# Encoder layer with 32 experts: the first expert's rows from a one-hot matmul, and the spare tables made in eight pieces

## The edit

The rows of expert 0 are no longer gathered. VectorE makes a one-hot table of expert 0's slots for each token tile, TensorE multiplies it with the normed tiles in eight matmuls, and ScalarE and VectorE copy the result to `xg`. GpSimd starts its gathers at expert 1, and SyncE no longer waits for a gather. ScalarE makes three high parts before the rows instead of two, and VectorE splits the rows before it makes the second low part. The spare tables, the gates and the last gates, made behind experts 1, 3 and 4 before, are cut into eight pieces behind experts 6 to 13, with the matmuls of the spare rows behind expert 10 and the loads of the last norm's parameters at a later request. The loads of the residual now share one semaphore, which VectorE waits for once, in full.

```diff
-                self.gathered = [put(f"gathered{i}", 8 * NE) for i in range(2)]
+                self.on_chip = 1 if first is None else 0
+                self.gathered = [put("gathered0", 8 * NE - 16), put("gathered1", 8 * NE)]
...
-            fetch(0)
-            fetch(1)
+            for e in range(begun, 2):
+                fetch(e)
...
             def turn_x(e):
                 wait(pe, S.xlo_done, e)
-                wait(pe, S.gathered[e % 2], 16 * (e // 2) + 16)
+                if e == 0 and S.on_chip:
+                    pe.wait_ge(first_copied, 2)
+                else:
+                    wait(pe, S.gathered[e % 2], 16 * (e // 2 + 1 - (S.on_chip if e % 2 == 0 else 0)))
...
-            high(0)
-            high(1)
+            for u in range(NSPLIT):
+                high(u)
...
-                high(4 * e + 2)
+                if 4 * e + 2 >= NSPLIT:
+                    high(4 * e + 2)
                 high(4 * e + 3)
...
             if begun < 1:
                 low(0)
-            low(1)
+                low(1)
+            x_low(0)
+            if begun == 1:
+                low(1)
             if ahead is not None:
                 ahead()
-            x_low(0)
...
-                    sp.dma_start(h2[:, t, :], v["h_dram"][t * P:(t + 1) * P, :]).then_inc(h_in[t], 16)
+                    sp.dma_start(h2[:, t, :], v["h_dram"][t * P:(t + 1) * P, :]).then_inc(h_in, 16)
...
                 first_weights(sp, (4, 6, 10))
-                wait(sp, S.gathered[0], 16)
 
                 def between(q):
-                    if q == 6 * 8:
+                    if q == 6 * 18:
...
+                pe.wait_ge(place_done, 1)
+                pe.wait_ge(h2_ready, NT)
+                for t in range(NT):
+                    for c in range(2):
+                        last = pe.matmul(gb[0][c * SLOTS:(c + 1) * SLOTS, :], first_one[:, t, :], h2[:, t, c * 512:c * 512 + 512],
+                                         start=(t == 0), stop=(t == NT - 1))
+                last.then_inc(first_rows, 1)
                 pe.wait_ge(table_done, 1)
...
-                    if e == 2:
+                    if e == 10:
                         pe.wait_ge(spare_done, 1)
...
+                    act.wait_ge(first_rows, 1)
+                    act.activation(xg[:, 0, 0:512], gb[0][0:SLOTS, :], ACT.Copy).then_inc(first_copied, 1)
...
                 for t in range(NT):
-                    dve.wait_ge(h_in[t], 16)
+                    if t == 0:
+                        dve.wait_ge(h_in, 16 * NT)
...
-                shifted(NT - 1)
                 dve.wait_ge(pos_done, 1)
                 pos = cp[:, 0:TE].rearrange("p (t e) -> p t e", t=NT)
+                chain.link(dve.scalar_tensor_tensor(first_at, pos[:, :, 0], 1.0, mask[:, :, 0], ALU.add, ALU.mult))
+                dve.scalar_tensor_tensor(first_one, bc(cn("count"), 1, NT), 1.0, bc(first_at, 2, SLOTS),
+                                         ALU.add, ALU.is_equal).then_inc(place_done, 1)
+                shifted(NT - 1)
...
                 wait(dve, S.hi_done, 1)
-                dve.wait_ge(turn_copied, 2 * NT)
                 dve.tensor_tensor(wlo[:, 0, :], raw[:, 0, :], whi[:, 0, :].bitcast(F32), ALU.subtract).then_inc(S.lo_done.sem, 1)
+                dve.wait_ge(first_rows, 1)
+                dve.tensor_copy(xg[:, 0, 512:DM], gb[0][SLOTS:P, :]).then_inc(first_copied, 1)
                 dve.wait_ge(rows_summed, 1)
...
                 def between(e):
-                    if e == 1:
-                        spare_rows()
-                    if e == 3:
-                        spare_experts()
-                    if e == 4:
-                        last_gates()
+                    if 6 <= e < 14:
+                        (spare_counts, spare_places, spare_blocks, spare_tables, spare_experts, token_gates, spare_slots, last_gates)[e - 6]()
...
-                for i in range(2):
-                    pool.memset(xg[:, i, :], 0.0).then_inc(zeroed, 1)
-                pool.wait_ge(zeroed, 2)
+                pool.memset(xg[:, 1, :], 0.0).then_inc(zeroed, 1)
+                pool.wait_ge(zeroed, 1)
...
-                pool_program(pool, S, NE, 0, NE - 2, 2)
+                pool_program(pool, S, NE, 0, NE - 2, 2, 1)
```

More of the change, by code:

```diff
@@ L1709, in back @@
         gf, bf, scratch = lng, lnb, cst[:, free_at:free_at + 2 * DM]
-        sel, rank, mask, earlier, m23, table, place_one = carve(
-            small_a, TE, TE, TE, 5 * NE, NE, 2 * NT * 2 * NE, 2 * NT * SLOTS)
+        sel, rank, mask, earlier, m23, table, place_one, first_at, first_one = carve(
+            small_a, TE, TE, TE, 5 * NE, NE, 2 * NT * 2 * NE, 2 * NT * SLOTS, NT, NT * SLOTS)
+        first_one = first_one.rearrange("p (t s) -> p t s", t=NT)
         gw_col, bw_col = carve(place_one, KT * NE, KT * NE)
@@ L1781, in back @@
         S2 = Signals(S)
-        kept_in, wo_in, h_in = [sem(f"kept_in{i}") for i in range(KT // 2)], [sem(f"wo_in{i}") for i in range(2)], [sem(f"h_in{i}") for i in range(NT)]
+        kept_in, wo_in, h_in = [sem(f"kept_in{i}") for i in range(KT // 2)], [sem(f"wo_in{i}") for i in range(2)], sem("h_in")
         ln_in, col_in, h2_out, last_out = sem("ln2_in"), sem("ln2_col_in"), sem("h2_out"), sem("h2_last_out")
@@ L1794, in back @@
         zeroed = sem("moe_zeroed")
+        first_rows, first_copied = sem("moe_first_rows"), sem("moe_first_copied")
         y_in = [sem(f"y_in{t}") for t in range(NT)]
@@ L1835, in sync_program, with pool_program @@
                     between(q)
-        def pool_program(pool, S, count, first, stores, rows=0):
+        def pool_program(pool, S, count, first, stores, rows=0, begun=0):
             def fetch(e):
@@ L2201, in _ @@
                     if i % NT == 0:
-                        pe.wait_ge(place_done, i // NT + 1)
+                        pe.wait_ge(place_done, 1 + i // NT + 1)
                     pe.matmul(cp[0:SLOTS, AT_ROWS:AT_ROWS + 2 * NE], place_one[:, i, :],
@@ L2359, in scaled @@
                 def scaled(t):
-                    chain.add(dve.scalar_tensor_tensor(h2[:, t, :], h2[:, t, :], mv[:, t, 0:1], lng, ALU.subtract, ALU.mult))
+                    return dve.scalar_tensor_tensor(h2[:, t, :], h2[:, t, :], mv[:, t, 0:1], lng, ALU.subtract, ALU.mult)
                 def shifted(t):
@@ L2386, in _ @@
                     dve.wait_ge(turned, 2 * t + 2)
-                    scaled(t)
+                    chain.add(scaled(t))
                     if t < NT - 1:
@@ L2464, in _, with spare_counts @@
                 wait(dve, S.hi_done, 1)
-                dve.wait_ge(turn_copied, 2 * NT)
                 dve.tensor_tensor(wlo[:, 0, :], raw[:, 0, :], whi[:, 0, :].bitcast(F32), ALU.subtract).then_inc(S.lo_done.sem, 1)
+                dve.wait_ge(first_rows, 1)
+                dve.tensor_copy(xg[:, 0, 512:DM], gb[0][SLOTS:P, :]).then_inc(first_copied, 1)
                 dve.wait_ge(rows_summed, 1)
                 dve.tensor_scalar(rows_in[:, 0:NE], cp[0:SLOTS, AT_ROWS:AT_ROWS + NE], float(FAR), None, ALU.add).then_inc(rows_done, 1)
-                def spare_rows():
-                    blocks = SEQ // SLOTS - 1
+                blocks = SEQ // SLOTS - 1
+                def spare_counts():
                     chain.add(dve.tensor_tensor(more_e, bc(cp[:, TE:TE + NE], 2, blocks), bc(cn("steps"), 1, NE), ALU.is_gt))
@@ L2478, in spare_rows, with spare_places @@
                     chain.link(dve.tensor_tensor_scan(extra[:, 1, :], extra[:, 3, :], extra[:, 0, :], 0.0, ALU.mult, ALU.add))
+                def spare_places():
                     chain.add(dve.tensor_tensor(extra[:, 2, :], extra[:, 1, :], extra[:, 0, :], ALU.subtract))
@@ L2481, in spare_rows, with spare_blocks @@
                     chain.add(dve.tensor_tensor(spare_one, bc(whose[:, 1, :], 2, SLOTS), bc(cn("count"), 1, 2 * NT), ALU.is_equal))
+                def spare_blocks():
                     chain.link(dve.tensor_tensor(at_expert, ki, bc(extra[:, 2, :], 1, 2 * NT), ALU.mult))
@@ L2485, in spare_rows, with spare_tables @@
                     chain.link(dve.scalar_tensor_tensor(whose[:, 2, :], whose[:, 0, :], 1.0, whose[:, 2, :], ALU.min, ALU.mult))
+                def spare_tables():
                     for c in range(2):
@@ L2501, in spare_experts, with token_gates @@
                     chain.link(dve.tensor_copy(flag[:, :], eov))
+                def token_gates():
                     for k in range(2):
@@ L2508, in spare_experts, with spare_slots @@
                     chain.link(dve.scalar_tensor_tensor(gate_tok[:, :, :], sk[:, 0:2, :], 1.0 / ALPHA, bc(sk[:, 3, :], 1, 2), ALU.mult, ALU.mult))
+                def spare_slots():
                     dve.wait_ge(spare_summed, 1)
```

## What the kernel has to compute

```python
def layer(h):
    h = layer_norm(alpha * h + hybrid_mixer(h), ln_mix_g, ln_mix_b)        # "h2" in the kernel
    ffn = moe_ffn(h, router_w, router_b, w1, w3, w2)
    return layer_norm(alpha * h + ffn, ln_ffn_g, ln_ffn_b)

def moe_ffn(h, router_w, router_b, w1, w3, w2):
    scores = sigmoid(h @ router_w)
    # one of 8 groups of 4 experts per token, then the best 2 experts inside it
    expert, gate = route(h, router_w, router_b)
    # for each expert e, with the rows x of the tokens that chose it:
    #   y = (silu(x @ w1[e]) * (x @ w3[e])) @ w2[e]
    # out[token] += gate * y
```

## Where the time went without the edit

| what | value |
|---|---|
| median of three runs | 1255.78 us |
| profiled execution, its own time | 1252.94 us |
| its span in the trace | 1251.1 us |
| granted TensorE clock, mean | 0.959 |
| busy: PE, DVE, ACT, POOL | 1114.5, 785.5, 600.4, 233.8 us |
| weight requests `wraw<-in_moe_w` | 96 of 2048 KB, 24.6 us from issue to landing |
| share of the final chain by DMA of weights | 24% |

### Its profile

The page is one execution under the profiler, slowest core; times in us unless marked ns, Lnnn a source line. Parts: engine busy times, 40 slices in busy tenths (PEclk is TensorE's granted clock), DMA queues, the critical chain, the costliest instruction groups (busy, mean ns, idle before and its releaser), DMA issues.

```text
span 1251.1 us, 15586 instructions
## 1 busy us (share of the span) xinstructions
PE 1114.5 (89%) x6050; PEld 804.0 (64%) x6050; DVE 785.5 (63%) x1001; ACT 600.4 (48%) x783; POOL 233.8 (19%) x178
## 2 busy tenths in 40 slices
PE   5999999989999999989999499998898888888874
PEld 4788866776767677767578356655565555555542
DVE  6678762675354544533565698976666777666766
ACT  7353435555423324223222366765555566665643
POOL 1000080013413313220000101222222222222100
PEclk9999999999999999999999599999989999989997
DMA  7323421135221212310764699999999999999971
GB/s 257 102 68 102 137 86 48 35 95 193 59 72 56 85 43 68 85 43 34 282 233 196 265 355 406 407 404 405 407 409 407 409 408 414 410 402 414 410 325 69
DMA packets 84352, 284.74 MB, mean 228 GB/s; under 512 B 7368, under 2 KB 57160, under 8 KB 71344
## 3 DMA queue, kind: packets, MB, share of 16 engines
q1 hardware_dynamic: 79168, 274.93, 57.5%
q0 software_dynamic: 4960, 8.22, 1.9%
q10 hardware_dynamic: 144, 0.52, 0.1%
HBM read 269.13 MB, written 22.56 MB: 233 GB/s over the span
## 4 chain that ended last, share of the span: by engine, by line
DMA 26%; PE 13%; DVE 7%; ACT 3%; issue 3%; POOLq 0%; SPq 0%; DVEq 0%; ACTq 0%
DMA wraw<-in_moe_w 24%; DVE wlo L2015 3%; PE hb L2153 3%; ACT whi L1957 2%; PE yb L1922 2%; PE hb L1894 2%; PE hb L2135 2%; PE hb L1895 2%; PE yb L2153 1%; DVE xs L2019 1%; DVE s L2025 1%; DMA y_dram<-ys,rows_out 1%; DMA wraw<-y_dram 1%; PE tx L2173 1%; PE yb L2135 1%
## 5 line engine op out<-in xcount | busy, mean ns | idle before, releaser
L2015 DVE TENSOR_TENSOR wlo<-wraw,whi 128x2048 fp32r<-128x2048 f32 x127 | 287.3, 2286 | 117.7 <-ACT whi L1957 117.6
L1957 ACT ACTIVATE whi<-wraw 128x2048 fp32r<-128x2048 f32 x128 | 241.7, 1909 | 145.1 <-DMA wraw<-in_moe_w 128.8
L1894 PE MATMUL hb<-whi,xs 128*128 128x512 f32 x512 | 222.3, 434 | 48.4 <-DVE wlo L2015 46.2
L1895 PE MATMUL hb<-wlo,xs 128*128 128x512 f32 x512 | 210.4, 411 | 0.0
L1894 PEld LDWEIGHTS hb<-whi,xs 128*128 128x128 f32 x512 | 102.2, 200 | 104.9 <-DVE wlo L2015 67.0
L1256 PE MATMUL fill_ps<-h_part,gws 128*128 128x512 f32 x576 | 159.9, 418 | 0.3 <-DVE gws L1501 0.3
L1922 PE MATMUL yb<-wraw,act_t 128*64 128x512 f32 x512 | 119.9, 611 | 8.3 <-issue 2.9
L370 PE MATMUL pj<-h_part,wsplit 128*128 128x512 f32 x528 | 126.2, 398 | 0.0
L1256 PEld LDWEIGHTS fill_ps<-h_part,gws 128*128 128x128 f32 x576 | 105.1, 192 | 27.5 <-issue 5.8
L370 PEld LDWEIGHTS pj<-h_part,wsplit 128*128 128x128 f32 x528 | 99.0, 188 | 24.6 <-issue 3.4
L1895 PEld LDWEIGHTS hb<-wlo,xs 128*128 128x128 f32 x512 | 102.2, 200 | 18.8
(11 more groups left out here) (424 smaller groups left out, 1709.3 us busy)
## 6 DMA issues: line engine op xcount, KB each, us to landing
wraw<-in_moe_w SPq DMA_DIRECT2D x96, 2048.0 KB, 24.6
h<-in_w_in SPq DMA_DIRECT2D x24, 512.0 KB, 4.6
kTok<-in_w_in SPq DMA_DIRECT2D x6, 1024.0 KB, 5.4
vTok<-in_w_in SPq DMA_DIRECT2D x6, 1024.0 KB, 5.5
h<-in_w_in SPq DMA_DIRECT2D x4, 1024.0 KB, 5.3
h<-in_w_branch SPq DMA_DIRECT2D x16, 256.0 KB, 2.8
y_dram<-state SPq DMA_DIRECT2D x8, 512.0 KB, 6.3
kept_dram<-h SPq DMA_DIRECT2D x16, 256.0 KB, 2.1
```

The lines of the kernel that those rows point to most:

```text
L1894: pe.matmul(bank[:, :], lhs, whi[:, u % NSPLIT, cols], start=(half == 0 and kk == 0), stop=False)
L1895: last = pe.matmul(bank[:, :], lhs, wlo[:, u % NSPLIT, cols], start=False, stop=(half == 1 and kk == 3))
L1957: act.activation(whi[:, u % NSPLIT, :], raw[:, room, :], ACT.Copy).then_inc(S.hi_done.sem, 1)
L2015: dve.tensor_tensor(wlo[:, u % NSPLIT, :], raw[:, room, :], whi[:, u % NSPLIT, :].bitcast(F32), ALU.subtract).then_inc(S.lo_done.sem, 1)
```

## Measured

The kernel needs nearly the same time, 0.34% less.

The changed kernel takes 1250.86 us (median of 20 runs, 1245.79 to 1254.66) against 1255.42 us for the kernel before (20 runs, 1249.24 to 1259.14). The ratio is 0.9966 with a 95% interval of 0.9953 to 0.998, so it is faster by about 4.3 us (0.34% of 1255.42), inside the band of 0.5%.

The account below looks back on a forecast made before the run. Mixer and router bind until about 700 us, the load queue from about 720 to 1220 us. A queue full 2 us earlier plus about 1.5 us of closed holes gives 3.5 to 4 us: 1252 us, 8 in 10 between 1247 and 1256.5.

Parts of the forecast that it names:

- The load queue binds from about 720 us, and only its idle time counts.: Weight loads, about 720 to 1220 us: 5.1 us per 2048 KB; removed idle queue time near 700 to 750 us moves the end.
- The second refill, not the first, closes the queue's idle time.: Weight queue: fourth low part at about 716 us, just as the first refill ends; from there full 2 us earlier.
- The first refill comes 3.9 us later than before.: Weight ring: second low part follows the rows' own split, so the first refill starts at about 711.2 instead of 707.35 us.
- The first product of the first expert starts 1.3 us earlier.: TensorE, after one-hot product (7.2 us), row numbers (1.7 us) and 2.7 us more: first product at 708.7 instead of 710.04 us.
- The fourth low part, and with it the second refill, comes 2 us earlier.: Splitting of the first expert's weights: fourth low part ends at about 716 instead of 718.1 us.
- The third high part, made ahead, helps the fourth low part.: Splitting of the first expert's weights: the third high part no longer waits; fourth low part at about 716 us.
- Moving the spare tables closes 1.5 us of later holes.: Load queue holes, as at 748 to 752 us: tables moved behind expert 6, where DVE has 30% free, close about 1.5 us.
- 3.5 to 4 us in all, 1252 us.: Whole kernel: queue full 2 us earlier plus about 1.5 us of later holes; faster by over 0.5% given 0.22.
- the start: Load queue where the experts begin: full 2 us earlier, from about 716 us, when the first refill ends.
- The feared way to the other side: Half-clock one-hot product delays the fourth low part to 720 us or later, pieces delay refills: 1259 us; slower by over 0.5%: 0.06.

Follow-up runs that it names:

- the first pair of times: Changed kernel, 1250.9 us (20 runs), against the changed kernel with the spare tables put back behind experts 1, 3 and 4, 1247.1 us (6 runs).

## Review

### Why the prediction was right in size and wrong in its parts

The main cause of the gain is the rows of the first expert made on the chip: they let the second refill of the weight ring be asked for 4.8 us earlier, and the load queue, which sets the end of the kernel from there on, is full that much sooner. (A refill is SyncE's request for the next 2 MB of weights. The second one waits for the fourth low part, VectorE's half of the splitting of the first expert's weights.) Counted from ScalarE's sigmoid of the router's scores, the request came at 24.6 to 25.6 us in all five traces of kernels with the one-hot rows and at 29.8 to 30.6 us in all four without. From the sigmoid to the end these took 556.4 to 559.3 us (mean 558.0) and 562.6 to 563.4 us (mean 563.0). The 5.0 us between these means match the 5.1 us between the mean requests (25.0 and 30.1 us). In the changed kernel with only the spare tables put back, two traces took 557.9 and 557.8 us from the sigmoid, though the times of that kernel scatter: ratios of 0.9928 and 0.998 to the kernel before, on two occasions. All five kernels with the one-hot rows also have the new order of high and low parts; what the order alone is worth was not measured.

What was forecast, step by step:

- *The load queue binds from about 720 us, and only its idle time counts.* Right. In the last 300 us of weights both kernels move 409 to 410 GB/s. Outside of the first 200 us behind the sigmoid nothing changed.
- *The second refill, not the first, closes the queue's idle time.* Right, as far as one trace shows it. With the second low part made ahead of the copy of the rows, the first refill was asked for 5.7 us earlier than in the change. The queue ran dry in front of the second (112 GB/s for 4 us), and the time from sigmoid to end, 558.7 us, lay among those of the others. In that trace TensorE also waited 2.2 us for the gather of the next expert's rows, which ran beside the early refill.
- *The first refill comes 3.9 us later than before.* Wrong size; 20.7 against 19.3 us behind the sigmoid is 1.4 us later, as the rows were ready sooner than forecast.
- *The first product of the first expert starts 1.3 us earlier.* Wrong size; it was 3.3 us (18.6 against 21.9 us behind the sigmoid). The start of the one-hot product was forecast to 0.1 us (9.0 us behind the sigmoid). Its length was set at 7.2 us, as if TensorE stayed at half clock; it took 6.1 us, since the granted clock, 0.50 until 705 us, was 0.98 at 705 to 706 us. The matmuls of the row numbers behind it, set at their old 1.7 us, took 0.9 us.
- *The fourth low part, and with it the second refill, comes 2 us earlier.* Wrong size, and the step that missed most: it came 4.8 us earlier (25.23 instead of 30.05 us behind the sigmoid). The 3.3 us above are one part. The other 1.5 us lie between first product and request, 8.1 us before and 6.6 us after: the first eight products now run at full clock instead of half (2.2 against 3.9 us). This part was left out of the sum. That it is the clock is read from the rows (one product took 0.43 us before and 0.23 us after) and not from a run that changes it alone: the two kernels made to isolate it, with unused matmuls during the gather, lost the clock again before or at the first product and showed nothing of it. In one trace of the one-hot rows in which the clock fell during these products, the distance was 7.1 us.
- *The third high part, made ahead, helps the fourth low part.* No effect to be seen: before, the fourth high part (ScalarE's half of the splitting) waited 2.9 us for the first eight products, not for the third high part, and after it waits 3.05 us for them.
- *Moving the spare tables closes 1.5 us of later holes.* Open. In the traces the holes do close in part (410 instead of 396 GB/s in the 20 us where they lay), but the tables moved alone left the time from sigmoid to end at 562.9 against 563.0 us, with a ratio of 0.9983 (0.9966 to 1.0). Side by side the changed kernel was 3.5 us faster than the one with the tables put back, and in the first pair of times 3.8 us slower; the traces disagree in sign as well, by 1.5 us each way.
- *3.5 to 4 us in all, 1252 us.* Measured about 4.3 us, 1250.86 us. That the sum came out near is luck in part: the start was set too small by some 2.7 us, and the tables were given 1.5 us, which the traces do not show at the end. The feared way to the other side, the one-hot product at half clock holding up the row numbers until the fourth low part comes at 720 us, did not come about: the product took 6.1 us, and the fourth low part was done 25.2 us behind the sigmoid, where 720 us would have been 31.9.

The Trainium skill, in "TensorE: Matmul & The Clock Gate", section "What's actually happening", says that the array's clock is gated by how busy TensorE has been of late. The trace of the changed kernel agrees with the direction: the granted clock was 0.50 in the first 5 us of the one-hot product, which followed 2.0 us of idle time, and 0.98 at 705 to 706 us, within it.

### What to carry to other kernels

When a stream of loads sets the end, look for the request behind which its queue is never empty again, and follow back what that one waits for; here making an earlier request sooner only moved the hole. A store followed by a gather of the same rows (6.3 + 3.5 us here) can be replaced by a one-hot matmul (6.1 us) if the tiles are still on the chip. The product was worth more than its difference here, since the dependent products then ran at full clock in four traces of five. So a forecast should not take the half clock of an idle stretch for the whole of what replaces it: the one-hot product took between 5.0 and 6.5 us in five traces, not the 7.2 us of half clock throughout.

### What the runs showed that was not expected

- After an idle stretch of 1.5 us in front of the first products the clock fell in some executions and not in others. With 14 unused matmuls in the kernel before, TensorE busy from 701 to 710 us, the clock fell to 0.74 and then 0.50; in the changed kernel the idle stretch at 708.1 to 709.6 us left it at 1.00; with the tables put back it held in one trace and fell in the other, at 706 to 707 us.
- The times scatter by some 9 us from lowest to highest of 20 runs, and a good part of that lies in front of the router. The sigmoid began anywhere from 687.7 to 691.8 us in nine traces. From there to the end the four traces without the one-hot rows stayed within 0.8 us and the five with them within 2.9 us, and the two groups lie 3.3 us apart at their nearest. The medians keep the groups apart too (1247.1 to 1251.5 us with the one-hot rows, 1254.1 to 1255.4 us without), but spread by 4.4 us within the first.
